# Expert biases of a hybrid decoder step: from bias matmuls to PSUM banks opened by ScalarE from broadcast rows

## The chip, the cores and the metric

The kernel runs on one core of a Trainium2 chip. The metric is the device time of one execution in microseconds. Before the change it is 1576.64 us, the median of 3 runs (1576.19 to 1577.05). Names of engines: PE is TensorE, PEld its weight loads, DVE is VectorE, ACT is ScalarE, POOL is GpSimd, SP is SyncE, whose queue issues the loads.

## What is computed

One step of a decoder layer for 512 prompt tokens and 8 sample tokens of width 1024: a mixer (mLSTM and window attention), then a mixture of 32 experts of which each token takes 4. The change touches the experts alone:

```
g = xb @ w_gate[e] + b_gate[e];  u = xb @ w_up[e] + b_up[e]
g = minimum(g, 7);  u = clip(u, -7, 7)
h = (u + 1) * (g * sigmoid(1.702 * g))
out = h @ w_down[e] + b_down[e]
```

All matrices are 1024 x 1024 in float32. The reference's blocks of 128 rows are only its way to group tokens by expert; a sum over the 4 experts of a token, weighted by the gates, gives the result.

## The kernel before

**Tiles.** Everything up to the router takes the first 395 us of the profiled span. After it comes a loop over the experts (one pass of 32, since no expert has more than `CAP` = 96 tokens; further passes are skipped by a branch). For an expert, at most 96 tokens are gathered (POOL, indirect DMA from `xhat_rows`, L648), transposed on PE, multiplied with the gate, up and down matrices, and added to `y_rows` in HBM by an accumulating indirect DMA (POOL, L656).

**Pieces.** Each expert's weights are 12 pieces of 1 MB: 0 to 3 are gate, 4 to 7 up, 8 to 11 down. A piece goes through a chain: SP loads it into one of 8 ring slots (L527); ACT rounds it to fp32r into one of 4 further slots (`round_piece`, L906); DVE writes the rest, weights minus rounded weights, over the loaded slot (`split`, L432); PE multiplies (`product`, L1567): 12 matmuls a piece, rounded times rounded, rounded weights times the rest of the tokens, rest of the weights times rounded tokens. SP loads piece k when piece k-8 has been used, ACT rounds piece k when piece k-4 has been used. The semaphore `pieces_used` tells both.

**Biases before.** `b_gate` and `b_up` of all experts stand in SBUF as 32 rows of high parts and 32 rows of low parts (`e_bias_r`), made once. POOL makes a selector (`picks`, L643) with a one in the expert's two rows, and `bias_rows_of` runs two matmuls 128x96x512 for the gate banks ps0 and ps1 ahead of piece 0, and two for the up banks ps2 and ps3 ahead of piece 4. They open the accumulation of these banks.

**Order of an expert.** No scheduler sets it: each engine's program is written out by hand, in the blocks of `hybrid_step`. PE: the list of the next expert's tokens (5 small matmuls), bias and pieces 0 to 3, bias and pieces 4 to 6, `transpose_h(0)`, piece 7, `transpose_rows` of the next expert's tokens (into ps6 and ps7), piece 8, `transpose_h(1)`, pieces 9 to 11. h is transposed back into ps0 and ps1. ACT and DVE turn the transposes into rounded and rest blocks `eX` (tokens) and `eH` (h): `round_blocks` and `rest_of_blocks`. The semaphores are `ex_ready`, `hhi_ready` and `hlo_ready`; `h_ready` says that half of h stands in `hrow`.

**After the last expert** the loop has run three pieces ahead. SP therefore loads 3 more gate pieces of expert 0 (L543), whose results are not used, and then reads `y_rows` back for the final norm.

Of the kernel before, what the change touches and what calls it, by code (L numbers as in the profile page):

```python
# [25 lines left out]
F32 = mybir.dt.float32  # L26
# [7 lines left out]
P = 128  # L34
# [90 lines left out]
def hybrid_step(nc, a, o):  # L125

    with ExitStack() as ctx:
# [71 lines left out]
        e_bias = [reg_t[:, 2960:3984], reg_c[:, 0:D]]  # L199
        e_bias_r = [split_view("reg_t", 4120, 2960, [P, D]), split_view("reg_c", 2304, 0, [P, D])]  # L200
        tmp_r = [split_view("reg_c", 2304, D, [64, D]), split_view("reg_z", NZ * TT, z0 + 3 * D, [64, D])]
        e_bias_tmp_r = [tmp_r[0][32:64, :], tmp_r[1][32:64, :]]
# [5 lines left out]
        pick = split_view("reg_p", 1536, 1280, [P, 2 * CAP])[:, :].rearrange("p (b n) -> p b n", b=2)  # L208
# [164 lines left out]
        bias_hi, bias_lo = sem("bias_hi"), sem("bias_lo")  # L373
# [10 lines left out]
        pick_ready, sg_ready, yrow_ready = sem("pick_ready"), sem("sg_ready"), sem("yrow_ready")  # L384
# [53 lines left out]
        def _(sp):  # L438
# [60 lines left out]
            for half in range(2):  # L499
                sp.dma_start(e_bias[0][32 * half:32 * half + 32, :], a["b_gate"][0]).then_inc(bias_rows_in, 16)  # L500
# [6 lines left out]
            for half in range(2):  # L507
                sp.dma_start(e_bias[1][32 * half:32 * half + 32, :], a["b_up"][0]).then_inc(bias_rows_in, 16)
# [4 lines left out]
                         ).then_inc(mixs_in, 16)  # L513

            def load_experts(base):
                with sp.Fori(0, NE // 2) as pair:
                    used = sp.snap(pair * (2 * N_PIECE) + base * N_PIECE)
                    for k in range(2 * N_PIECE):
# [7 lines left out]
                        alone(sp, pieces_used, used + (k + N_FIRST - RING + 1))  # L526
                        sp.dma_start(ring[:, slot_of(k), :].rearrange("p (c n) -> p c n", c=4 if m == 1 else 2),  # L527
# [18 lines left out]

            alone(sp, pieces_used, all_used)
# [10 lines left out]
        def _(pool):  # L558
# [75 lines left out]
            for m in range(2):  # L634
                pool.memset(e_bias_r[m][64:128, :].bitcast(F32), 0.0)
            pool.drain()
# [3 lines left out]

            def picks(u, e):

                pool.tensor_copy(pick[:, u, :], id64[:, e].to_broadcast([P, CAP])).then_inc(pick_ready, 1)  # L643
# [24 lines left out]
            picks(0, slice(0, 1))  # L668
            with pool.Fori(0, PASSES) as again:
                with pool.If(again * CAP < most):  # L670
                    with pool.Fori(0, NE // 2) as pair:
                        t = [pool.snap(again * NE + pair * 2 + k) for k in range(4)]
                        t8 = pool.snap(again * (8 * NE) + pair * 16)
                        for u in range(2):
                            alone(pool, ex_psum, t[u + 1])
                            gather(1 - u, t[u + 2])
                            picks(1 - u, bass.ds(pair * 2 + (u + 1), 1))
# [9 lines left out]
        def _(act):  # L687
# [205 lines left out]
            act.wait_ge(bias_rows_in, 16 * 7)  # L893
            for m in range(2):
                act.activation(e_bias_tmp_r[m], e_bias[m][32:64, :], ACT.Copy)
                act.activation(e_bias_r[m][0:32, :], e_bias[m][0:32, :], ACT.Copy).then_inc(bias_hi, 1)
# [25 lines left out]
            round_blocks(eX, 6, 0, 2).then_inc(xhi_ready, 1)  # L922
# [19 lines left out]

            with act.Fori(0, PASSES) as again:
                with act.If(again * CAP < most):
                    with act.Fori(0, NE // 2) as pair:
# [3 lines left out]
                        for u in range(2):  # L949
# [18 lines left out]
                            round_blocks(eX, 6, 0, 2).then_inc(xhi_ready, 1)  # L968
# [30 lines left out]
        def _(dve):  # L999
# [391 lines left out]
            for m in range(2):  # L1391
                dve.wait_ge(bias_hi, m + 1)
                raw, hi = e_bias[m][32:64, :], e_bias_tmp_r[m].bitcast(F32)
                dve.tensor_tensor(e_bias_r[m][32:64, :], raw, hi, ALU.subtract).then_inc(bias_lo, 1)
# [170 lines left out]
        def _(pe):  # L1565
# [338 lines left out]
            def transpose_h(q, t):  # L1904

                pe.wait_ge(h_ready, t * 2 + (q + 1))
                for c in range(4):
                    last = tr(ps[q][:, c * CAP:(c + 1) * CAP], hrow[0:CAP, (4 * q + c) * P:(4 * q + c + 1) * P], CAP)
# [115 lines left out]
```

## Time and profile before

| | |
|---|---|
| median of 3 runs | 1576.64 us |
| the profiled execution | 1576.4 us |
| its span, first to last instruction | 1574.6 us |
| PE busy | 1473.7 us, 94% of the span |
| DVE busy | 1284.3 us, 82% |
| ACT busy | 1048.9 us, 67% |
| HBM read | 445.24 MB |
| loads issued by SP | 1 MB each, median 5.8 to 7.8 us from issue to landing |

A busy share is an average over the span; the loop over experts lasts from about 395 to 1547 us, and what counts there is one expert's period. The rows below are from that loop unless they say otherwise. "DMA share" is the mean busy share of the core's 16 DMA engines; packets can overlap, so it can pass 1. The chain of waits is followed back from the last instruction; the time of a step in it says that nothing else released the next one later.

### The profile page before, as it was taken

The page shows a single profiled execution, that of the slowest core. Times are in us where ns is not written, and L with a number is a line of the kernel's source. Part 1 is how long each engine was busy: PE and PEld are TensorE (multiplying, and loading weights), DVE is VectorE, ACT ScalarE, POOL GpSimd, SP SyncE. Part 2 cuts the span into 40 slices and gives each one's busy share as a digit, 9 for nine tenths or more (in the row PEclk, how much of TensorE's full clock was granted, in tenths as well). Part 3 has the DMA queues.
Part 4 walks back from the last instruction along what each step waited for, and adds up shares of the span by engine and source line. Part 5 has one row for each costly group of instructions (what it writes and reads, how often), then busy time and mean ns, then how long its engine had stood idle before and what let it go on. Part 6 is the DMA issues. An engine that isn't in the chain of part 4 may idle for free.

```text
span 1574.6 us, 22062 instructions
## 1 busy us (share of the span) xinstructions
PE 1473.7 (94%) x7211; PEld 1054.1 (67%) x7211; DVE 1284.3 (82%) x1376; ACT 1048.9 (67%) x991; POOL 209.0 (13%) x190
## 2 busy tenths in 40 slices
PE   2899999893999999999999999999999999999993
PEld 1798864552677777777777777777777777777772
DVE  5234426646899999999999999999999999999996
ACT  3234421341777778777777878787778788777875
POOL 1000001100011211111111122111111111211110
PEclk9999999795999999999999999999999999999997
DMA  7521030334899999999999999999999999999994
GB/s 245 118 88 54 3 126 1 86 122 162 313 367 364 367 365 361 366 377 375 370 366 366 372 363 366 368 364 374 371 371 369 367 369 368 365 366 359 371 363 173
DMA packets 169527, 463.83 MB, mean 295 GB/s; under 512 B 13396, under 2 KB 27352, under 8 KB 169224
## 3 DMA queue, kind: packets, MB, share of 16 engines
q1 hardware_dynamic: 155336, 430.24, 73.3%
q0 software_dynamic: 7392, 21.50, 6.1%
q10 hardware_dynamic: 6768, 11.70, 2.6%
q8 instruction: 17, 0.28, 0.1%
q14 instruction: 14, 0.11, 0.0%
HBM read 445.24 MB, written 23.39 MB: 298 GB/s over the span
## 4 chain that ended last, share of the span: by engine, by line
PE 89%; DMA 4%; DVE 3%; ACT 2%; issue 1%; ACTq 1%; DVEq 0%; POOLq 0%; SPq 0%
PE ps L1567 84%; PE ps L1570 5%; DMA sc_bias<-reg_p 3%; DMA reg_p<-in_w_in 1%; DVE ring_r L432 0%; DMA reg_a<-xhat_rows,slot_tok 0%; DMA y_rows<-reg_a,slot_dst 0%; ACT reg_z L986 0%; ACT ring_r L737 0%; DVE ring L1171 0%; DMA ring<-y_rows 0%; DMA reg_x<-in_x_prompt 0%; DVE reg_z L1506 0%; DVE ring_r L1036 0%; ACT ring L708 0%
## 5 line engine op out<-in xcount | busy, mean ns | idle before, releaser
L1567 PE MATMUL ps<-ring_r,reg_z_r 128*96 128x512 f32 x4608 | 1098.7, 395 | 0.0
L1567 PEld LDWEIGHTS ps<-ring_r,reg_z_r 128*96 128x96 f32 x4608 | 737.8, 162 | 309.4
L432 DVE TENSOR_TENSOR ring_r<-ring,ring_r 128x2048 fp32r<-128x2048 f32 x387 | 875.1, 2287 | 43.2 <-ACT ring_r L906 42.2
L906 ACT ACTIVATE ring_r<-ring 128x2048 fp32r<-128x2048 f32 x387 | 738.8, 1915 | 152.2 <-PE ps L1567 149.1
L648 POOL DMA_INDIRECT reg_a<-xhat_rows,slot_tok x33 | 66.0, 2000 | 1033.5 <-DVE slot_tok L1450 1033.5
L1567 PE MATMUL ps<-reg_a_r,ring_r 128*128 128x260 f32 x576 | 113.3, 292 | 7.1 <-ACT reg_z L747 7.1
L917 ACT ACTIVATE reg_z_r<-ps 128x384 fp32r<-128x384 f32 x130 | 59.5, 484 | 88.5 <-PE ps L1570 88.5
L1567 PEld LDWEIGHTS ps<-reg_a_r,ring_r 128*128 128x128 f32 x576 | 93.8, 195 | 8.2 <-issue 8.2
L656 POOL DMA_INDIRECT y_rows<-reg_a,slot_dst x33 | 75.7, 2294 | 37.6 <-ACT reg_a L939 32.5
L747 ACT ACTIVATE reg_z<-ps 128x260 f32<-128x260 f32 x36 | 13.8, 387 | 89.5 <-PE ps L1567 78.2
L1462 DVE TENSOR_TENSOR reg_z_r<-ps,reg_z_r 128x384 fp32r<-128x384 f32 x130 | 68.6, 548 | 0.0
L1570 PE MATMUL ps<-ident,reg_x 96*128 96x96 f32 (+2 forms) x301 | 42.7, 268 | 12.8 <-DVE reg_c_r L1028 8.5
L1530 DVE TENSOR_SCALAR reg_x<-ps 96x512 f32<-96x512 f32 x64 | 43.7, 683 | 13.4 <-PE ps L1567 13.4
L1085 DVE SCALAR_TENSOR_TENSOR ring<-ps,ring 128x256 f32<-128x256 f32 (+1 forms) x32 | 12.4, 389 | 51.0 <-PE ps L1570 50.9
L1570 PEld LDWEIGHTS ps<-ident,reg_x 96*128 96x128 f32 (+2 forms) x301 | 36.3, 151 | 26.1 <-issue 10.0
L939 ACT ACTIVATE reg_a<-ps,slot_gate 96x512 f32<-96x512 f32 x66 | 41.3, 674 | 13.6 <-PE ps L1567 13.6
L1532 DVE SCALAR_TENSOR_TENSOR reg_x<-reg_x,reg_b 96x512 f32<-96x512 f32 x64 | 44.1, 689 | 4.8
L1567 PE MATMUL ps<-ring,reg_a 128*128 128x512 f32 (+1 forms) x96 | 46.2, 634 | 0.6 <-DVE reg_a L1257 0.6
L643 POOL CAST reg_p_r<-reg_t 128x96 fp32r (+1 forms) x33 | 46.0, 1393 | 0.1
L1524 DVE SCALAR_TENSOR_TENSOR reg_b<-ps,reg_b 96x512 f32<-96x512 f32 x64 | 41.1, 682 | 2.4
L1567 PE MATMUL ps<-reg_c_r,ring_r 128*128 128x260 f32 x144 | 41.8, 290 | 0.0
L956 ACT ACTIVATE reg_b<-ps,small 96x512 f32<-96x512 f32 x64 | 39.7, 670 | 0.0
(307 smaller groups left out, 999.5 us busy)
## 6 DMA issues: line engine op xcount, KB each, us to landing
ring<-in_w_gate SPq DMA_DIRECT2D x131, 1024.0 KB, 6.7
ring<-in_w_up SPq DMA_DIRECT2D x128, 1024.0 KB, 5.8
ring<-in_w_down SPq DMA_DIRECT2D x128, 1024.0 KB, 7.8
ring<-in_w_in SPq DMA_DIRECT2D x9, 1024.0 KB, 5.2
ring<-in_w_out SPq DMA_DIRECT2D x4, 1024.0 KB, 9.3
reg_x<-in_x_prompt SPq DMA_DIRECT2D x4, 512.0 KB, 4.8
ring<-in_x_prompt SPq DMA_DIRECT2D x4, 512.0 KB, 5.4
xhat_rows<-reg_b ACTq DMA_DIRECT2D x4, 512.0 KB, 3.3
```

What stands on the lines that cost most here:

```text
L432: return eng.tensor_tensor(rest_r(k), w, rounded_r(k).bitcast(F32), ALU.subtract)
L643: pool.tensor_copy(pick[:, u, :], id64[:, e].to_broadcast([P, CAP])).then_inc(pick_ready, 1)
L648: pool.indirect_dma_start(xg[0:CAP, u, :], None, xhat_rows[:, :], bass.IndirectOffsetOnAxis(slot_tok[0:CAP, u:u + 1], 0), bounds_check=TT ...
L656: pool.indirect_dma_start(y_rows[:, :], bass.IndirectOffsetOnAxis(slot_dst[0:CAP, u:u + 1], 0), yrow[0:CAP, u, :], None, compute_op=ALU.ad ...
L906: act.activation(rounded_r(k), ring[:, slot_of(k), :], ACT.Copy).then_inc(hi_ready, 1)
L917: last = act.activation(out[:, 0, 4 * q:4 * q + 4, :], ps[bank + q][:, 0:4 * CAP].rearrange("p (c n) -> p c n", c=4), ACT.Copy)
L939: last = act.activation(yrow[0:CAP, u, 512 * q:512 * q + 512], ps[4 + q][0:CAP, :], ACT.Copy, scale=slot_gate[0:CAP, u:u + 1])
L1462: last = dve.tensor_tensor(out[:, 1, 4 * q:4 * q + 4, :], ps[bank + q][:, 0:4 * CAP].rearrange("p (c n) -> p c n", c=4), out[:, 0, 4 * q:4 ...
L1530: dve.tensor_scalar(hrow[0:CAP, cs], ps[2 + q][0:CAP, :], LIMIT, -LIMIT, ALU.min, ALU.max)
L1532: dve.scalar_tensor_tensor(hrow[0:CAP, cs], hrow[0:CAP, cs], 1.0, eS[0:CAP, cs], ALU.add, ALU.mult).then_inc(h_ready, 1)
L1567: return pe.matmul(out, lhsT, rhs, start=start, stop=stop, skip_group_check=True)
L1570: return pe.transpose(out, in_, ident[0:k, 0:k])
```

## The change

For each expert, SP issues two more DMAs ahead of the expert's first piece: `b_gate[e]` and `b_up[e]`, each a row of 4 KB in HBM that is broadcast to 96 partitions of the tiles `e_bias`. ACT copies these tiles into the four PSUM banks (`open_banks`), two copies of 96x512 for the gate and two for the up banks, and PE accumulates on top of them. The bias matmuls, POOL's selectors and the making of the high and low bias rows are gone. So that ps0 to ps3 can be opened early, h is transposed into ps4 and ps7, the next expert's tokens are transposed before piece 7 instead of after it, and ACT's and DVE's work on `eX` is cut in two.

```diff
+            def load_e_bias(e):
+                sp.dma_start(e_bias[0], a["b_gate"][0][e, :].to_broadcast([CAP, D])).then_inc(e_bias_in, 16)
+                sp.dma_start(e_bias[1], a["b_up"][0][e, :].to_broadcast([CAP, D])).then_inc(e_bias_in, 16)
...
                         alone(sp, pieces_used, used + (k + N_FIRST - RING + 1))
+                        if k % N_PIECE == 0:
+                            load_e_bias(bass.ds(pair * 2 + k // N_PIECE, 1))
...
+            load_e_bias(slice(0, 1))
             alone(sp, pieces_used, all_used)
...
+            def open_banks(m):
+                for q in range(2):
+                    last = act.activation(ps[2 * m + q][0:CAP, :], e_bias[m][:, 512 * q:512 * q + 512], ACT.Copy)
+                last.then_inc(opened, 1)
+
+            act.wait_ge(e_bias_in, 32)
+            open_banks(0)
+            open_banks(1)
             with act.Fori(0, PASSES) as again:
...
                             act.wait_ge(hT_psum2, t0 * 2 + (2 * u + 1))
-                            round_blocks(eH, 0, 0, 1).then_inc(hhi_ready, 1)
-                            for n in range(10, 12):
-                                round_piece(k + n, p12, p48)
+                            round_blocks(eH, 4, 0, 1).then_inc(hhi_ready, 1)
                             act.wait_ge(ex_psum, t0 + u + 2)
-                            round_blocks(eX, 6, 0, 2).then_inc(xhi_ready, 1)
+                            round_blocks(eX, 6, 0, 1).then_inc(xhi_ready, 1)
+                            round_piece(k + 10, p12, p48)
+                            act.wait_ge(pieces_used, p12 + (N_FIRST + k + 8))
+                            round_blocks(eX, 6, 1, 2).then_inc(xhi_ready, 1)
+                            round_piece(k + 11, p12, p48)
+                            act.wait_ge(e_bias_in, t0 * 32 + (32 * u + 64))
+                            act.wait_ge(h_ready, t0 * 2 + (2 * u + 1))
+                            open_banks(0)
                             act.wait_ge(hT_psum2, t0 * 2 + (2 * u + 2))
-                            round_blocks(eH, 0, 1, 2).then_inc(hhi_ready, 1)
-                            for n in range(12, 15):
-                                round_piece(k + n, p12, p48)
+                            round_blocks(eH, 6, 1, 2).then_inc(hhi_ready, 1)
+                            round_piece(k + 12, p12, p48)
+                            act.wait_ge(h_ready, t0 * 2 + (2 * u + 2))
+                            open_banks(1)
+                            round_piece(k + 13, p12, p48)
+                            round_piece(k + 14, p12, p48)
...
-                            pe.wait_ge(pick_ready, t + 1)
-                            bias_rows_of(0, 0, u)
+                            pe.wait_ge(opened, t * 2 + 1)
                             for n in range(4):
                                 product(k + n, 0, eX, p12)
-                            pe.wait_ge(ybias_ready, NTILE)
-                            bias_rows_of(1, 2, u)
+                            pe.wait_ge(opened, t * 2 + 2)
                             for n in range(4, 7):
                                 product(k + n, 2, eX, p12)
+                            pe.wait_ge(yrow_ready, t + 1)
                             transpose_h(0, t)
+                            transpose_rows(1 - u, t8 + (16 if u == 0 else 32))
                             product(k + 7, 2, eX, p12)
-                            transpose_rows(1 - u, t8 + (16 if u == 0 else 32))
-                            pe.wait_ge(yrow_ready, t + 1)
                             pe.wait_ge(hlo_ready, t * 2 + 1)
                             product(k + 8, 4, eH, p12, opens=True)
+                            pe.wait_ge(ex_ready, t + 2)
                             transpose_h(1, t)
                             product(k + 9, 4, eH, p12)
```

On SP, at the border between two experts, the queue of loads reads before (down pieces of one expert, then gate pieces of the next; REGISTER_ALU and ISA rows are waits and address arithmetic):

```order
L527 DMA ring<-in_w_down 128x2x1024
L109 REGISTER_ALU
L527 ISA
L527 DMA ring<-in_w_gate 128x2x1024
L109 REGISTER_ALU
```

Here nothing but the wait for a free slot stands between two pieces. With the change it reads:

```order
L525 DMA ring<-in_w_down 128x2x1024
L109 REGISTER_ALU
L508 ISA
L508 DMA reg_t<-in_b_gate 96x1024
L509 DMA reg_c<-in_b_up 96x1024
L525 ISA
L525 DMA ring<-in_w_gate 128x2x1024
```

The two broadcasts stand in the same queue as the weights, between piece 11 of one expert and piece 0 of the next.

On ACT, in the second expert of a pair, from the first half of h (`reg_z_r6656` is eH, `reg_z_r5120` is eX, `ring_r0` a rounded piece) the order before is:

```order
L917 ACTIVATE reg_z_r6656_51<-ps0 128x384
L905 REGISTER_ALU
L906 ACTIVATE ring_r0_71<-ring 128x2048
L905 REGISTER_ALU
L906 ACTIVATE ring_r0_71<-ring 128x2048
L967 REGISTER_ALU
L917 ACTIVATE reg_z_r5120_50<-ps6 128x384
L917 ACTIVATE reg_z_r5120_50<-ps7 128x384
L969 REGISTER_ALU
L917 ACTIVATE reg_z_r6656_51<-ps1 128x384
```

Between the halves of h stand two rounded pieces and both halves of the next tokens. With the change, from the second half of the next tokens on, it is:

```order
L904 ACTIVATE reg_z_r5120_50<-ps7 128x384
L893 ACTIVATE ring_r0_66<-ring 128x2048
L967 REGISTER_ALU
L933 ACTIVATE ps0<-reg_t 96x512
L933 ACTIVATE ps1<-reg_t 96x512
L970 REGISTER_ALU
L904 ACTIVATE reg_z_r6656_51<-ps7 128x384
L890 REGISTER_ALU
L892 REGISTER_ALU
L893 ACTIVATE ring_r0_66<-ring 128x2048
L933 ACTIVATE ps2<-reg_c 96x512
L933 ACTIVATE ps3<-reg_c 96x512
```

The copies into ps0 and ps1, and the wait for the broadcast rows ahead of them, now stand in front of the second half of h, which PE needs for pieces 10 and 11.

## Rows read from the trace of the kernel before

**Rows 1.** the page: PE's row of part 1, the DMA row of part 2 (40 slices).

```profile
PE 1473.7 (94%) x7211; PEld 1054.1 (67%) x7211; DVE 1284.3 (82%) x1376; ACT 1048.9 (67%) x991; POOL 209.0 (13%) x190
...
DMA  7521030334899999999999999999999999999994
```

**Rows 2.** the chain of waits, 820 to 930 us: start us, us, what.

```profile
821.68 29.07 PE ps L1567 x129
850.76 0.33 PE ps L1570 x4
851.09 2.79 PE ps L1567 x12
...
857.66 29.09 PE ps L1567 x129
```

**Rows 3.** timeline of PE at an expert's start: start us, us, what.

```profile
829.83 0.51 PE L1567 MATMUL ps<-reg_t_r,reg_t_r 128*96 x5
830.20 0.69 PE L1567 MATMUL ps<-reg_t_r,reg_p_r 128*96 128x512 f32 x2
```

**Rows 4.** groups by shape, 600 to 1400 us: busy us, mean ns | idle before.

```profile
L1462 DVE TENSOR_TENSOR reg_z_r<-ps,reg_z_r 128x384 fp32r<-128x384 f32 x92 | 48.6, 548 | 0.0
...
L1530 DVE TENSOR_SCALAR reg_x<-ps 96x512 f32<-96x512 f32 x45 | 30.8, 683 | 9.2 <-PE ps L1567 9.2
...
L939 ACT ACTIVATE reg_a<-ps,slot_gate 96x512 f32<-96x512 f32 x44 | 27.5, 674 | 9.4 <-PE ps L1567 9.4
...
L959 ACT ACTIVATE reg_b<-reg_b,small 96x1024 f32<-96x1024 f32 x22 | 25.4, 1154 | 1.5
```

**Rows 5.** windows: stretch, length, busy us of PE PEld DVE ACT POOL, PEclk, DMA share, GB/s.

```profile
811.00:823.00 12.00, 12.00 (x64) 8.72 (x63) 11.42 (x15) 9.23 (x9) 0.00 (x0) 1.00 1.03 415
823.00:837.00 14.00, 14.00 (x66) 9.89 (x65) 13.73 (x13) 11.74 (x10) 3.14 (x3) 1.00 1.01 351
837.00:847.00 10.00, 10.00 (x45) 7.02 (x44) 8.83 (x6) 8.23 (x7) 2.60 (x1) 1.00 1.02 310
847.00:859.00 12.00, 12.00 (x64) 8.68 (x63) 11.45 (x15) 9.20 (x9) 0.00 (x0) 1.00 1.03 415
859.00:873.00 14.00, 14.00 (x66) 9.90 (x65) 13.73 (x12) 10.37 (x8) 3.38 (x2) 1.00 1.01 374
873.00:883.00 10.00, 10.00 (x45) 7.00 (x44) 8.62 (x6) 8.23 (x7) 2.61 (x2) 1.00 1.03 328
883.00:895.00 12.00, 12.00 (x64) 8.70 (x63) 11.42 (x14) 9.22 (x9) 0.00 (x0) 1.00 1.03 414
895.00:909.00 14.00, 14.00 (x66) 9.90 (x65) 13.70 (x12) 11.76 (x10) 3.19 (x3) 1.00 0.99 357
909.00:919.00 10.00, 10.00 (x45) 7.02 (x44) 8.82 (x6) 8.23 (x7) 2.55 (x1) 1.00 1.01 334
```

**Rows 6.** windows, ahead of the loop, while five pieces are queued at once.

```profile
369.00:381.00 12.00, 2.36 (x9) 1.91 (x9) 7.56 (x32) 0.22 (x1) 1.46 (x2) 0.50 1.04 394
```

**Rows 7.** DMA issues, 140 to 340 us, and a window of the landing norm row.

```profile
ring<-in_norm SPq DMA_DIRECT2D x1, 512.0 KB, 7.7
...
228.00:229.00 1.00, 1.00 (x8) 0.76 (x7) 1.00 (x2) 0.00 (x0) 0.00 (x0) 1.00 1.00 406
```

**Rows 8.** the page's DMA issues: KB each, median us to landing.

```profile
ring<-in_w_gate SPq DMA_DIRECT2D x131, 1024.0 KB, 6.7
```

**Rows 9.** timelines of ACT, PE and SP at the loop's start.

```profile
397.76 1.28 ACT L948 ACT_TABLE_LOAD   x1 [9.63 <-issue]
...
397.19 13.04 PE L1567 MATMUL ps<-ring_r,reg_z_r 128*96 128x512 f32 x48
...
402.05 8.68 SPq L527 DMA_DIRECT2D ring<-in_w_down  x4
```

**Rows 10.** timeline of SP, and the chain of waits, at the loop's end.

```profile
1517.34 8.69 SPq L527 DMA_DIRECT2D ring<-in_w_down  x4
...
1541.22 5.56 PE ps L1567 x24
```

More of the change, by code:

```diff
@@ L197, in hybrid_step @@
         id64 = reg_t[:, 3990:3990 + NE + 1]
[L199 to L202, printed above, removed]
+        e_bias = [reg_t[0:CAP, 2960:3984], reg_c[0:CAP, 0:D]]
         b_down = reg_w[:, 1024:2048]
@@ L372, in hybrid_step @@
         late_in, bias_rows_in = sem("late_in"), sem("bias_rows_in")
-        bias_hi, bias_lo = sem("bias_hi"), sem("bias_lo")
+        e_bias_in, opened = sem("e_bias_in"), sem("opened")
         onehot_ready, list_psum, slots_ready = sem("onehot_ready"), sem("list_psum"), sem("slots_ready")
@@ L383, in hybrid_step @@
         lo_ready = sem("lo_ready")
[L384 removed]
+        sg_ready, yrow_ready = sem("sg_ready"), sem("yrow_ready")
         h_ready, hT_psum2, hhi_ready, hlo_ready = sem("h_ready"), sem("hT_psum2"), sem("hhi_ready"), sem("hlo_ready")
@@ L498, in _ @@
             sp.dma_start(fn_bc, a["final_norm"].rearrange("(a n) -> a n", a=1).to_broadcast([P, D])).then_inc(late_in, 16)
-            for half in range(2):
-                sp.dma_start(e_bias[0][32 * half:32 * half + 32, :], a["b_gate"][0]).then_inc(bias_rows_in, 16)
             sp.wait_ge(state_out, 16 * 3)
@@ L506, in _ @@
             sp.wait_ge(kc_psum, NB)
-            for half in range(2):
-                sp.dma_start(e_bias[1][32 * half:32 * half + 32, :], a["b_up"][0]).then_inc(bias_rows_in, 16)
             sp.wait_ge(*datt_ready)
@@ L633, in _ @@
             pool.drain()
-            for m in range(2):
-                pool.memset(e_bias_r[m][64:128, :].bitcast(F32), 0.0)
-            pool.drain()
             pool.memset(b_down_r[96:128, :].bitcast(F32), 0.0)
@@ L667, in _ @@
             gather(0, 1)
-            picks(0, slice(0, 1))
             with pool.Fori(0, PASSES) as again:
@@ L892, in _ @@
             xhat_to_rows(3)
[L893 to L896, printed above, removed]
+            act.wait_ge(bias_rows_in, 16 * 3)
             act.activation(b_down_tmp[64:96, :], b_down[64:96, :], ACT.Copy)
@@ L921, in _ @@
             act.wait_ge(ex_psum, 1)
-            round_blocks(eX, 6, 0, 2).then_inc(xhi_ready, 1)
+            round_blocks(eX, 6, 0, 2).then_inc(xhi_ready, 2)
             act.wait_ge(gateT_psum, 1)
@@ L1390, in _ @@
             dve.memset(route_r[:, :, :, 1].bitcast(F32), 1.0)
[L1391 to L1394, printed above, removed]
             dve.wait_ge(b3_hi, 1)
@@ L1498, in _ @@
             one_hot(1, slice(1, 2))
-            dve.wait_ge(xhi_ready, 1)
+            dve.wait_ge(xhi_ready, 2)
             rest_of_blocks(eX, 6, 0, 2).then_inc(ex_ready, 1)
@@ L1536, in _ @@
                                     dve.wait_ge(hhi_ready, t * 2 + 1)
-                                    rest_of_blocks(eH, 0, 0, 1).then_inc(hlo_ready, 1)
-                                rest_of_piece(k + 9 + q, p12)
-                            dve.wait_ge(xhi_ready, t + 2)
-                            rest_of_blocks(eX, 6, 0, 2).then_inc(ex_ready, 1)
+                                    rest_of_blocks(eH, 4, 0, 1).then_inc(hlo_ready, 1)
+                                    dve.wait_ge(xhi_ready, t * 2 + 3)
+                                    rest_of_blocks(eX, 6, 0, 1)
+                                    rest_of_piece(k + 9, p12)
+                            dve.wait_ge(xhi_ready, t * 2 + 4)
+                            rest_of_blocks(eX, 6, 1, 2).then_inc(ex_ready, 1)
+                            rest_of_piece(k + 10, p12)
                             dve.wait_ge(yrow_ready, t + 1)
@@ L1544, in _ @@
                             dve.wait_ge(hhi_ready, t * 2 + 2)
-                            rest_of_blocks(eH, 0, 1, 2).then_inc(hlo_ready, 1)
+                            rest_of_blocks(eH, 6, 1, 2).then_inc(hlo_ready, 1)
                             for n in range(11, 15):
@@ L1907, in transpose_h @@
                 for c in range(4):
-                    last = tr(ps[q][:, c * CAP:(c + 1) * CAP], hrow[0:CAP, (4 * q + c) * P:(4 * q + c + 1) * P], CAP)
+                    last = tr(ps[4 + 3 * q][:, c * CAP:(c + 1) * CAP], hrow[0:CAP, (4 * q + c) * P:(4 * q + c + 1) * P], CAP)
                 last.then_inc(hT_psum2, 1)
-            def bias_rows_of(m, bank, u):
-                for q in range(2):
-                    mm(ps[bank + q][0:CAP, :], pick[:, u, :], e_bias_r[m][:, 512 * q:512 * q + 512], stop=False)
             def product(k, bank, x, p12, opens=False):
```

6 lines of the change are left out of this document (removed).

## The prediction

> **What bounds the kernel now.** I read the page first: PE is busy for 94% of the span, and the DMA engines for nine tenths of nearly every slice from the loop on [rows 1]. Two resources are near full, so a share of the span decides nothing, and I went to the chain of waits inside the loop. There it is all PE: one expert starts at 821.68 and the next at 857.66, a period of 35.98 us, and no step in it belongs to another engine or to a transfer [rows 2]. PE is the bound, and the 32 periods are 1151 of the 1576 us.
>
> How near is the second resource? The windows cut three experts into three stretches [rows 5]. In the first 12 us the DMA engines move 415 GB/s; in the next 14 us 351, 374 and 357, mean 361; in the last 10 us 310, 328 and 334, mean 324. That makes 4.98 + 5.05 + 3.24 = 13.27 MB an expert. The last stretch is the one with the accumulating scatter and gathered rows beside the weights, and its share stays above 1.02, so I read its low rate as cost, not as idleness. The middle stretch is different: SP may only load when PE has used a piece, the queue has just worked off its backlog, and a load that is issued into an empty queue leaves a gap before its first bytes. So the DMA engines' spare time lies there.
>
> **Part 1: bias matmuls off PE (gain).** Four matmuls of 96x512 go. The first row of the chain has 129 matmuls in 29.07 us, ten pieces of 12, the list of 5 and the four of the biases; a piece alone is 2.79 us [rows 2]. The list takes 830.20 - 829.83 = 0.37 us [rows 3]. So the biases cost 29.07 - 27.85 - 0.37 = 0.85, say 0.9 us, and PE's own work falls to 35.1 us an expert. The transposes only move, and cost the same where they land. If PE stays the bound, 32 x 0.9 = 28.8 us go.
>
> **Part 2: the copies on ACT.** Four copies of 96x512 from SBUF to PSUM an expert. No row shows this; the nearest are 674 ns for 96x512 out of PSUM, and half of the 1154 ns for 96x1024 inside SBUF, 577 ns [rows 4]. I take 0.62 us each, 2.5 us an expert (2.3 to 2.7). ACT is busy 9.23 + 11.74 + 8.23 = 29.2 of 36 us [rows 5]; 31.7 fits in 35.1. DVE's work only changes its order: 11.42 + 13.73 + 8.83 = 34.0 us, which also fits, with 1.1 us to spare. POOL loses its selectors, which nobody waited for. These cost nothing while they stay inside the period.
>
> **Part 3: the broadcasts on the DMA queue (cost).** This is what I think decides. Each expert now brings 2 x 96 rows of 4 KB = 0.79 MB into the queue of the weights. The source is one row, but every partition's copy moves through the DMA engines: when the row of `norm2` was broadcast to 128 partitions, 512 KB, behind a 1 MB load, the window shows 406 GB/s, no better and no worse than weights [rows 7]. At 406 GB/s the two broadcasts cost 1.94 us. Bounds: 1.9 at 415, and 2.4 at the 324 of the last stretch [rows 5].
>
> Against it stands the idle time of the middle stretch. With a queue that is never empty that stretch would run at a rate between 394 GB/s (five pieces queued, mostly up pieces with their 2 KB rows) [rows 6] and 415 [rows 5]. At 405, between the two because the stretch holds both kinds, the idle time is 14 x (1 - 361/405) = 1.5 us; at 394 it is 1.2, at 415 it is 1.8. So the transfers of an expert need 36.0 - 1.5 = 34.5 us before the change, and 34.5 + 1.9 = 36.4 us after it (36.0 to 37.2 from the bounds). PE needs 35.1. **The DMA engines become the bound, at a longer period than PE has now.**
>
> [...]
>
> **The sum, as a stream of loads.** The ring is full when the loop starts, and the first new load is issued at 402.05 [rows 9]. The start slips: ACT enters its loop at 397.76, PE its first product at 397.19 [rows 9]; now PE waits for the first copies, which come after ACT has read the count, so about 397.5 + 1.2 = 398.7, 1.5 us later. The stream starts at 403.5 plus about 2 us to first bytes. It holds 376 pieces, 31.33 experts, at 34.5 us: 1081 us; and 31 pairs of broadcasts, 60 us. The last piece lands at 1546.6. (The same sum for before, at 36.0 an expert, gives 1532; the last load was issued at about 1526 [rows 10] and took some 7 us.)
>
> The end has one more term. ACT waits for the broadcasts of a 33rd expert before it rounds the second half of the last h, and these stand behind the three unused gate pieces: 3 x 2.5 + 1.9 = 9.5 us after the last piece has landed, 1556.1. Then copies 1.2, rounding and rest 1.0, and PE's last two pieces 5.56 [rows 10]: 1563.9. Before, these ended at 1541.22 + 5.56 = 1546.8. That is 17 us later. The scatter, the reload and the final norm follow as they do now. I take 15, since ACT's way out of the loop then runs partly beside PE's last pieces, and the sum is no finer than that. The profiled execution took 1576.4 us, 0.2 under the median of the runs, so the forecast is 1576.4 + 15 = **1591 us**.
>
> **Rivals.**
>
> *A: PE stays the bound, faster.* If the queue could carry 14.06 MB in 35.1 us, 401 GB/s over the whole period, the time is 1576.4 - 28.8 + 1.5 = 1549. For it: 415 GB/s over 12 us on end. Against it: no expert's mean is above 372, and the last stretch would have to rise from 324 to above 370, with the same gathers in it. Chance 0.12. It decides as soon as the idle time is above 2.8 us where I have 1.5. [...]
>
> *B: the two cancel.* If the spare time is 1.8 us and every gap closes, the transfers need 36.1 and the sum falls by 13 us, to 1578; a little less work in the end gives the time of before. Chance 0.10 for a result within 0.2%, about 3 us, the least that a measurement of this kernel can tell from none. Between A and B lies 0.04 more.
>
> *C: new waits, slower with a queue that copes.* PE now waits for the rest of both halves of the next tokens (`ex_ready`) before `transpose_h(1)`, since both use ps7. After piece 7 DVE has half of h to make, 2 x 0.69, and 0.55 for the rest block [rows 4]: 1.9 us, under piece 8's 2.79. If DVE comes 0.9 us late, because the rest of a piece stands in front, the cover is gone and PE loses up to 1.4 us an expert: period 36.5, time 1549 + 45 = 1594. It would show as PE waiting for DVE with loads that still land early. Chance 0.08.
>
> **The numbers.** Forecast 0.66; with C, slower by over 0.2% is 0.74. Within 0.2% 0.10, faster 0.16. The bounds of the period, 36.0 and 37.2, give about 31 x (-0.4) = -12 and 31 x 0.8 = +25 around 1591, 1579 to 1616. I cut the top to 1613, since both upper bounds together are unlikely, and draw the low end down to 1566 for part of A.
>
> **What would show it.** Right: from issue to landing a gate piece takes 12 to 16 us instead of 6.7 [rows 8], because the queue is never empty (8 slots x 36.4/12 = 24 us for a slot's round, less some 8 to 12 from landing to used); windows of the middle stretch at 395 to 410 GB/s instead of 361, the whole period at about 386; an expert's period of 36.4; PE idle for about 1.3 us an expert, mostly ahead of piece 10 or 0; ACT's rounding waits for loads; and the chain of waits has DMA steps inside the loop. At the end PE stands still for some 7 us more than elsewhere ahead of piece 10 of the last expert. Wrong: a period of 35.1 with loads that land in under 8 us (A), or PE's waits ended by DVE (C).

## The result and the profile after

The changed kernel takes 1729.62 us (median of 4 runs, 1717.69 to 1749.15) beside 1576.85 us for the kernel before: a ratio of 1.0939, 95% interval 1.0899 to 1.0978. One of the four runs, that of 1749.15, lies 1.8% above the fastest, counts as a slow run and is not in the ratio; the median of the other three is 1721.41 us, and it is what other runs are compared with below. That is 145 us slower. The forecast was 1591 us, slower by 15. The direction was right and the size was ten times too small. The profiled execution took 1721.4 us, 145.0 more than the one before; the sums below explain these 145.

The page of the changed kernel: part 1, then the DMA and GB/s rows of part 2, the shares of the chain in part 4 by engine, and the DMA issues of part 6 (KB each, median us from issue to landing).

```profile
PE 1493.3 (87%) x7083; PEld 1051.6 (61%) x7083; DVE 1285.1 (75%) x1374; ACT 1109.4 (65%) x1119; POOL 173.4 (10%) x155
...
DMA  7511030358999999999999999999999999999993
GB/s 239 118 56 50 3 115 19 117 189 287 369 363 356 355 348 344 339 339 338 336 341 343 345 347 355 354 339 353 345 358 348 335 348 343 347 342 335 363 345 115
...
PE 52%; DMA 33%; ACT 5%; DVE 4%; issue 2%; DVEq 1%; ACTq 1%; SPq 1%; POOLq 0%
...
ring<-in_w_gate SPq DMA_DIRECT2D x131, 1024.0 KB, 18.4
ring<-in_w_up SPq DMA_DIRECT2D x128, 1024.0 KB, 14.2
ring<-in_w_down SPq DMA_DIRECT2D x128, 1024.0 KB, 16.1
reg_t<-in_b_gate SPq DMA_DIRECT2D x33, 384.0 KB, 8.5
reg_c<-in_b_up SPq DMA_DIRECT2D x33, 384.0 KB, 17.2
```

A gate piece lands after 18.4 us instead of 6.7 [rows 8]: the queue is never empty, as forecast. (The two bias loads count on one semaphore, 16 each. So the 8.5 us of `in_b_gate` is the time at which half of the completions of both are in, and 17.2 us the time of the last.) But the rate did not rise with the queue. Windows of 600 to 1400 us, the kernel before and then the change (columns as in [rows 5]):

```profile
600.00:1400.00 800.00, 800.00 (x3764) 568.96 (x3763) 753.11 (x627) 633.37 (x490) 129.06 (x66) 1.00 1.01 369
```

```profile
600.00:1400.00 800.00, 717.30 (x3223) 499.41 (x3222) 663.68 (x551) 595.80 (x511) 90.07 (x38) 0.97 1.02 345
```

The DMA engines are as busy in both (1.01 and 1.02), and they move less per us with the change. At 345 GB/s the 14.06 MB of an expert (13.27 and 0.79) take 40.75 us. The loss is not spread evenly over an expert. These two windows follow the broadcasts that are issued at 808:

```profile
811.00:823.00 12.00, 10.72 (x56) 7.39 (x55) 11.78 (x13) 8.21 (x8) 0.00 (x0) 1.00 1.03 275
823.00:835.00 12.00, 9.21 (x37) 6.07 (x36) 8.24 (x8) 9.26 (x10) 0.00 (x0) 0.86 1.02 382
```

For 12 us the queue moves 275 GB/s at a share of 1.03, and then 382 again. The next expert shows the same (290 from 852 to 864, 384 in the 12 us after).

The chain of waits of the changed kernel, 800 to 900 us (start us, us, what), agrees. It is [rows 2] no longer:

```profile
808.40 16.78 DMA reg_c<-in_b_up
...
825.73 0.58 ACT ps L933
826.31 0.42 ACT reg_z_r L904
...
826.75 0.57 DVE reg_z_r L1462
...
827.44 21.67 PE ps L1570 x89
...
849.76 16.81 DMA reg_c<-in_b_up
```

From broadcast to broadcast it takes 849.76 - 808.40 = 41.36 us here. The steps close a circle: SP may issue the broadcasts when PE has used a piece; the second one has landed 16.8 us later, behind weights that are queued ahead of it and at the low rate of the window above; ACT waits for both, copies the gate's rows into the banks and only then rounds the second half of h; PE does pieces 10, 11 and the next five and so lets SP issue the next ones. The GB/s row falls from 369 to about 345 within some six slices of 43 us, and stays about there. The broadcasts of an expert at 808.0 and of the last one at 1620.2 lie 20 experts apart: 40.6 us each. 31 x (40.6 - 36.0) = 143 us, and that is the 145 but for the ends.

The end came as forecast. SP and PE of the changed kernel at the loop's end (timelines: start us, us, what):

```profile
1663.45 3.47 SPq L541 DMA_DIRECT2D ring<-in_w_gate  x3
1666.97 0.52 SPq L508 DMA_DIRECT2D reg_t<-in_b_gate  x1
```

```profile
1685.47 8.44 PE L1570 MATMUL ps<-ring_r,reg_z_r 128*96 128x512 f32 x24 [8.74 <-DVE reg_z_r L1462]
```

The 33rd bias load stands behind the three unused gate pieces, and PE stands still for 8.74 us ahead of piece 10. Its last two pieces take 8.44 us where they took 5.56 [rows 10].

### The profile page after: what moved, and what is told of

It reads as the page before. It is cut to its first block, busy times and chain, and to the rows that moved or that the text cites. A ratio compares the mean times of both kernels' runs of the same rounds, so it can differ in the third digit from the quotient of the medians.

```text
span 1719.6 us, 22214 instructions
## 1 busy us (share of the span) xinstructions
PE 1493.3 (87%) x7083; PEld 1051.6 (61%) x7083; DVE 1285.1 (75%) x1374; ACT 1109.4 (65%) x1119; POOL 173.4 (10%) x155
## 3 DMA queue, kind: packets, MB, share of 16 engines
q1 hardware_dynamic: 162536, 455.67, 76.2%
## 4 chain that ended last, share of the span: by engine, by line
PE 52%; DMA 33%; ACT 5%; DVE 4%; issue 2%; DVEq 1%; ACTq 1%; SPq 1%; POOLq 0%
PE ps L1570 48%; DMA reg_c<-in_b_up 17%; DMA ring<-in_w_up 10%; PE ps L1573 4%; DMA ring<-in_w_down 3%; DMA sc_bias<-reg_p 2%; DVEq L1531 1%; ACT ring_r L893 1%; DVE reg_z_r L1462 1%; ACT reg_b L955 1%; ACT ps L933 1%; DMA reg_p<-in_w_in 1%; ACT reg_z_r L904 0%; DVE reg_x L1530 0%; DVE reg_x L1532 0%
## 5 line engine op out<-in xcount | busy, mean ns | idle before, releaser
L1570 PE MATMUL ps<-ring_r,reg_z_r 128*96 128x512 f32 x4608 | 1121.2, 402 | 43.6 <-DVE reg_z_r L1462 41.2
L1570 PEld LDWEIGHTS ps<-ring_r,reg_z_r 128*96 128x96 f32 x4608 | 752.5, 165 | 371.2 <-issue 56.8
L1573 PE MATMUL ps<-ident,reg_x 96*128 96x96 f32 (+2 forms) x301 | 46.6, 284 | 96.8 <-DVE reg_x L1532 68.0
L1573 PEld LDWEIGHTS ps<-ident,reg_x 96*128 96x128 f32 (+2 forms) x301 | 33.8, 157 | 123.4 <-issue 90.5
L648 POOL DMA_INDIRECT y_rows<-reg_a,slot_dst x33 | 88.0, 2666 | 54.6 <-ACT reg_a L926 45.1
L933 ACT ACTIVATE ps<-reg_t 96x512 f32<-96x512 f32 x66 | 36.8, 588 | 46.0 <-DMA reg_c<-in_b_up 36.6
L1573 PE MATMUL ps<-ident,reg_a 96*128 96x96 f32 x264 | 33.9, 283 | 7.4 <-DMA reg_a<-xhat_rows,slot_tok 7.4
## 6 DMA issues: line engine op xcount, KB each, us to landing
ring<-in_w_gate SPq DMA_DIRECT2D x131, 1024.0 KB, 18.4
reg_c<-in_b_up SPq DMA_DIRECT2D x33, 384.0 KB, 17.2
```

What stands on the lines that cost most here:

```text
L648: pool.indirect_dma_start(y_rows[:, :], bass.IndirectOffsetOnAxis(slot_dst[0:CAP, u:u + 1], 0), yrow[0:CAP, u, :], None, compute_op=ALU.ad ...
L933: last = act.activation(ps[2 * m + q][0:CAP, :], e_bias[m][:, 512 * q:512 * q + 512], ACT.Copy)
L1570: return pe.matmul(out, lhsT, rhs, start=start, stop=stop, skip_group_check=True)
L1573: return pe.transpose(out, in_, ident[0:k, 0:k])
```

## Experiments

In every short diff "-" is the kernel named and "+" the experiment. Rates and windows are of 600 to 1400 us in each kernel. From a rate follows an expert's period as its bytes over the rate, and from that, less the 34.5 us of the prediction for transfers before, the price of the bias loads.

### No broadcasts in the loop: what does the rest of the change do?

```diff
-                        if k % N_PIECE == 0:
-                            load_e_bias(bass.ds(pair * 2 + k // N_PIECE, 1))
...
+            load_e_bias(slice(0, 1))
             load_experts(0)
...
-                            act.wait_ge(e_bias_in, t0 * 32 + (32 * u + 64))
```

All experts get the biases of expert 0 here; copies, transposes and order are the change's.

> The changed kernel without the broadcasts in the loop: the rows of expert 0 are loaded once ahead of it, and all experts use them, so the biases are those of expert 0 (that part of the computation is changed). Copies, transposes and their order stay. If the loads alone cost the time (theories on the source row, on the volume, on the 96 partitions alike): PE is the bound again at 35.1 us an expert, total near 1549, loads land in under 8 us. If the new order of copies and transposes costs it (waits between ACT, DVE and PE): the time stays above 1600.

1546.84 us, ratio 0.9813 (0.9792 to 0.9833). Window of the run without the broadcasts:

```profile
600.00:1400.00 800.00, 800.00 (x3764) 569.12 (x3763) 768.70 (x638) 693.03 (x594) 124.33 (x46) 1.00 1.02 378
```

PE is never idle, the period is 35.05 us (28.17 + 0.99 + 5.56 + 0.33 in the chain). Four copies an expert on ACT, the moved transposes and the halved work on `eX` cost nothing. This removes rival C, and shows that parts 1 and 2 of the prediction were right. All of the loss hangs on the broadcasts and on ACT's wait for them.

### The same broadcasts on the kernel before

In every second expert they stand one piece earlier here, before piece 11 (`k` is 23) instead of before piece 0.

```diff
+            def load_unused(e):
+                sp.dma_start(reg_w[0:CAP, 0:D], a["b_gate"][0][e, :].to_broadcast([CAP, D])).then_inc(unused_in, 16)
+                sp.dma_start(reg_w[0:CAP, D:2 * D], a["b_up"][0][e, :].to_broadcast([CAP, D])).then_inc(unused_in, 16)
...
+                        if k in (12, 23):
+                            load_unused(bass.ds(pair * 2 + k // N_PIECE, 1))
```

> The kernel before, with the same two broadcasts an expert into a part of SBUF that nobody reads in the loop (reg_w); biases still by matmul, old order of transposes and no copies. If the loads alone cost the time: period about 41 as in the changed kernel, total 1700 to 1725. If the cost comes from the wait of ACT for them or from the new order: period about 36.4, total near 1590.

1704.35 us, ratio 1.0811 (1.0790 to 1.0831). Nobody reads these tiles, so no wait is added, and the broadcasts alone cost 127 us.

```profile
600.00:1400.00 800.00, 742.45 (x3362) 517.06 (x3361) 675.99 (x560) 565.91 (x439) 141.96 (x59) 0.97 1.02 350
```

At 350 GB/s, 14.06 MB take 40.2 us. The circle of waits in the chain above is thus not the cause. It is how the slow queue shows. The changed kernel is 17 us longer than this run; 31 x (40.6 - 40.2) = 12 of them are the period, and this run has no bias load at the end for PE to wait for.

### Distinct source rows

```diff
-                sp.dma_start(e_bias[0], a["b_gate"][0][e, :].to_broadcast([CAP, D])).then_inc(e_bias_in, 16)
+                sp.dma_start(e_bias[0], a["w_gate"][0][e, 0:CAP, :].rearrange("e p n -> (e p) n")).then_inc(e_bias_in, 16)
```

The up rows likewise. The banks are opened with weight rows, so the biases are left out.

> The two broadcasts read 96 different rows of 4 KB (the first 96 rows of the expert's gate and up matrices) instead of one row 96 times; same bytes, same destination, same queue, the values added as biases are wrong ones. Theory of the single source row: packets go back to 159 to 165 ns, period about 36.4 us, total about 1591. Theory of the volume, or of the 96 partitions: time stays near 1721, period 41.2, packets near 300 ns while the rows are loaded.

1724.84 us, ratio 1.0914 (1.0879 to 1.0949), 343 GB/s. With one row read 96 times it was 1721.41 us and 345 GB/s, so that is not what costs.

### 128 partitions instead of 96

```diff
-        e_bias = [reg_t[0:CAP, 2960:3984], reg_c[0:CAP, 0:D]]
+        e_bias = [reg_t[:, 2960:3984], reg_c[:, 0:D]]
...
-                sp.dma_start(e_bias[0], a["b_gate"][0][e, :].to_broadcast([CAP, D])).then_inc(e_bias_in, 16)
+                sp.dma_start(e_bias[0], a["b_gate"][0][e, :].to_broadcast([P, D])).then_inc(e_bias_in, 16)
```

> The row is broadcast to 128 partitions instead of 96, so 1.05 MB an expert instead of 0.79, 8 partitions for each of the 16 DMA engines, as the norm2 row was. Theory of the 96 partitions (6 an engine do not match the layout of the 128): faster than 1721 although more is moved, period near 37. Theory of the single source row, or of the volume: slower, by a third of the broadcasts' cost, 6.7 x 1/3 = 2.2 us an expert, 1721 + 70 = 1790.

1613.52 us, ratio 1.0238 (1.0216 to 1.0260). A third more bytes, and 108 us less:

```profile
600.00:1400.00 800.00, 768.53 (x3546) 541.31 (x3545) 726.22 (x606) 654.69 (x565) 99.59 (x42) 0.99 1.03 386
```

14.32 MB at 386 GB/s are 37.1 us, and 37.1 - 34.5 = 2.6 us for 1.05 MB. By bytes at the 406 GB/s of [rows 7] it would be 2.58. The sum of the prediction, 34.5 + 2.58, holds to a tenth here; and the row that it took its price from was a transfer to 128 partitions. For the change, 40.6 - 34.5 = 6.1 us for 0.79 MB. The 34.5 is an estimate, but it can't be much too low: the run without broadcasts moved its 13.27 MB in 35.05 us. With 35.05 in its place the prices are 2.0 and 5.5 us, their least.

### Smaller transfers: three of 32 rows, 64 and 32 rows

```diff
-                sp.dma_start(e_bias[0], a["b_gate"][0][e, :].to_broadcast([CAP, D])).then_inc(e_bias_in, 16)
-                sp.dma_start(e_bias[1], a["b_up"][0][e, :].to_broadcast([CAP, D])).then_inc(e_bias_in, 16)
+                for m, name in enumerate(("b_gate", "b_up")):
+                    for part in range(3):
+                        sp.dma_start(e_bias[m][32 * part:32 * part + 32, :], a[name][0][e, :].to_broadcast([32, D])
+                                     ).then_inc(e_bias_in, 16)
```

> The changed kernel, with each 96-row broadcast issued as three of 32 rows (2 rows for each of the 16 DMA engines, where one of 96 gives 6). The same 0.79 MB to the same places. [...]

And one of 64 and one of 32 rows:

```diff
-                    for part in range(3):
+                    for p0, rows in ((0, 64), (64, 32)):
```

> The changed kernel, with each 96-row broadcast issued as one of 64 rows (4 rows an engine) and one of 32 (2 rows an engine). [...] If three of 32 is slow and this is faster, the price follows the rows per engine of one DMA, fewer being dearer; if this is the slower one, it is the count of 4 rows that matters.

1753.08 us, ratio 1.1106 (1.1052 to 1.1161), and 1746.20 us, ratio 1.1101 (1.1054 to 1.1147); both at 336 GB/s. For both I expected 1590 to 1605 us if only six rows an engine (96 over 16 in the mean) were an unlucky number, and 1700 us or more if everything but 128 rows were dear. The first fell. What remained: 128 rows are special, or the place of the rows is. (The two have more transfers for the same bytes, so what the number of transfers adds is not separated.)

### The place alone: 64 rows at partitions 0 to 63 or at 32 to 95

Rows at 128 partitions were cheap, and 96, 64 + 32 and three times 32 rows from partition 0 on were all dear. Either the number of rows or their place can make them so. Two runs with the same number, 64, at two places separate these. I expected 1610 to 1680 us with partitions 0 to 63 and 1576 to 1585 us with 32 to 95, from an assumption on which DMA engine writes which rows; no run shows it. In the kernel with unread loads:

```diff
-                sp.dma_start(reg_w[0:CAP, 0:D], a["b_gate"][0][e, :].to_broadcast([CAP, D])).then_inc(unused_in, 16)
+                sp.dma_start(reg_w[32:96, 0:D], a["b_gate"][0][e, :].to_broadcast([64, D])).then_inc(unused_in, 16)
```

or `reg_w[0:64, 0:D]`, and `b_up` likewise.

> The kernel before, plus two broadcasts an expert that nobody reads, each of 64 rows of 4 KB (0.52 MB an expert), to partitions 0 to 63. [...] Rival R (only a full 128 rows is cheap, wherever they lie): the same as with partitions 32 to 95. Rival B (bytes alone, 1.3 us as in the half change): 1576 to 1580 us.

> As the run with partitions 0 to 63, but the same two broadcasts of 64 rows go to partitions 32 to 95: same bytes, same rows an engine, same number of packets. [...] Rival R: the same as with partitions 0 to 63, 1610 us or more.

Partitions 0 to 63: 1682.34 us, ratio 1.0686 (1.0657 to 1.0714). Partitions 32 to 95: 1578.23 us, ratio 1.0016 (1.0003 to 1.0029). The windows, in this order:

```profile
600.00:1400.00 800.00, 742.52 (x3408) 516.23 (x3407) 683.46 (x564) 574.27 (x445) 152.69 (x60) 0.99 1.01 348
```

```profile
600.00:1400.00 800.00, 800.00 (x3764) 568.71 (x3763) 752.60 (x626) 634.18 (x491) 135.52 (x66) 1.00 1.03 382
```

The same bytes, count and shape, 32 partitions further on, and 104 us apart. At 348 GB/s 13.79 MB are 39.6 us, 5.1 for the two loads. At 382 PE is never idle, and the loads fit into what the queue had to spare, so this run bounds their price and does not measure it. In the records of SP's 4 KB packets (of weights and of broadcasts alike, 600 to 1400 us), one in eight takes over 220 ns with the rows at 0 to 63 and one in 25 with the rows at 32 to 95, about as in the kernel before (one in 26); their means are 185 and 168 ns. So the destination decides. Of the two times that I expected, 1578 us lies in its range, and 1682 us lies 2 us above the range of the other.

The records do not tell which engine writes which partition, so two forecasts that came near do not show the assumption behind them. Two things in the records bear on the cause. First, the slow packets come together: of those over 220 ns, 69% in the change and 46% with the rows at 0 to 63 run while at least 15 of them are under way at once, and 7% with the rows at 32 to 95. So nearly all 16 engines are slow at the same time. Had the engines unequal shares of the bytes, I would expect the opposite, some idle and the packets no longer than before; but with the change fewer than 15 packets are under way in only 2.7% of the window, against 6.0% in the kernel before. Second, each load has 16 completions in the trace. For a weight load whose records are complete, the last completion comes 4.9 us after the fifteenth with the rows at 0 to 63 (median of 121 loads), and 0.07 us after it with the rows at 32 to 95 (165 loads). Why one part falls behind stays open. Rows for 96 partitions that begin at partition 32 were not tried either.

### Half of the change

Gate bias by a broadcast to 128 partitions, up bias by two matmuls as before. The core of the edit:

```diff
-                sp.dma_start(e_bias[1], a["b_up"][0][e, :].to_broadcast([CAP, D])).then_inc(e_bias_in, 16)
...
-                            pe.wait_ge(opened, t * 2 + 2)
+                            bias_rows_of(1, 2, u)
```

> Half of the change: the gate's bias is broadcast, to 128 rows (0.52 MB an expert), and copied into the banks by ACT; the up bias comes from two matmuls as before the change. By the model of the prediction with the price that the 128-row run showed (2.6 us for 1.05 MB, so 1.3 for half): transfers need 34.5 + 1.3 = 35.8 us, PE 35.05 + 0.45 = 35.5; period 35.8 us and 1565 to 1575 us, that is 2 to 12 us faster than before. If the 128-row broadcast is free while there is idle time in the queue, the period is 35.5 and the time 1560. Rival: the wait for the broadcast at the border and the queue's burst cost as in the 128-row run whatever the bytes: 1590 or more.

1576.32 us, ratio 1.0000 (0.9990 to 1.0010), a miss by 1 us over the top of what I expected. Where no transfer is late the chain shows a period of 35.51 us, but at 385 GB/s 13.79 MB need 35.8, and DMA steps such as `939.61 13.27 DMA ring<-in_w_down` take 11% of the span (4% in the kernel before, nearly all of it ahead of the loop). With two resources within 1% of each other, the gain of one is lost in waits for the other; that is my reading of the chain, and no run separates it.

### No bytes at all: POOL spreads the rows

```diff
-                sp.dma_start(e_bias[0], a["b_gate"][0][e, :].to_broadcast([CAP, D])).then_inc(e_bias_in, 16)
+                sp.dma_start(bias_row[0], a["b_gate"][0][e, :]).then_inc(e_bias_in, 16)
...
+            def spread_bias():
+                for m in range(2):
+                    pool.partition_broadcast(e_bias[m], bias_row[m], channels=CAP).then_inc(spread, 1)
...
                             alone(pool, rows_out[1 - u], t8 + 16)
+                            alone(pool, e_bias_in, again * (NE * 32) + pair * 64 + (32 * u + 64))
+                            spread_bias()
```

> The changed kernel, but SP loads only the two rows (4 KB each) into partition 0, and POOL spreads each over 96 partitions inside SBUF; ACT's copies and PE's order are the change's. 0.79 MB an expert leaves the queue. If the DMA bytes are all that costs, the time is that of the run without broadcasts in the loop, 1547 us, at a period of 35.05 us. [...] A POOL that takes over 5 us a spread would show as ACT waiting for POOL.

1577.73 us, ratio 1.0002 (0.9993 to 1.0012). The chain, 848 to 856 us, and POOL's timeline:

```profile
848.11 1.01 PE ps L1583 x12
849.14 0.50 ACT reg_z_r L914
...
850.14 3.21 DVE ring_r L429
...
855.23 0.55 PE ps L1583 x4
855.78 28.17 PE ps L1580 x125
```

```profile
847.88 2.30 POOL L664 PARTITION_BROADCAST reg_t<-reg_c  x1 [9.89 <-DMA reg_c<-in_b_up]
850.04 1.30 POOL L664 PARTITION_BROADCAST reg_c<-reg_c  x1
```

While POOL spreads, a split on DVE (L429) takes 3.21 us instead of 2.29, and it stands just where PE waits for DVE: the period is 35.83 us instead of 35.05. That the spread holds DVE up is what these times show; by what, no run shows. The next two runs move the spread.

```diff
-                        if k % N_PIECE == 0:
-                            load_e_bias(bass.ds(pair * 2 + k // N_PIECE, 1))
+                        if k % N_PIECE == 9:
+                            alone(sp, opened, sp.snap(pair * 4 + base * 2 + (2 if k == 9 else 4)))
+                            load_e_bias(bass.ds(pair * 2 + 1 if k == 9 else (pair * 2 + 2) % NE, 1))
```

> As the run in which POOL spreads the two rows, but SP loads them before piece 9 instead of before piece 0 of the next expert, so that they land some 8 us earlier and POOL's 3.4 us fall into the stretch before h is formed, where DVE works off its queue, instead of right behind the first transposes of h, where PE waits for DVE. In that run the period was 35.83 us, and one split of 3.21 us instead of 2.29 stood on the chain just there. Theory C (place of the contention): the 0.9 us leave the chain, DVE's total of some 34.7 us fits, and the period falls to 35.1 to 35.3 us: 1548 to 1556 us. Rival T (total): DVE has no room for it wherever it lies, since its work then arrives late at h by the same 0.9 us; period 35.7 or more, 1572 us or more.

1570.13 us, ratio 0.9947 (0.9928 to 0.9965), a miss: 14 us above the range of Theory C and 2 us below that of T. POOL did not start earlier, since the spread stood behind its wait for the scatter:

```profile
847.43 1.30 POOL L665 PARTITION_BROADCAST reg_t<-reg_c  x1 [8.07 <-DMA y_rows<-reg_a,slot_dst]
```

In the last run the row loads stand before piece 5, and the spread before POOL's gather and scatter:

```diff
+                            alone(pool, e_bias_in, again * (NE * 32) + pair * 64 + (32 * u + 64))
+                            spread_bias()
                             alone(pool, ex_psum, t[u + 1])
                             gather(1 - u, t[u + 2])
```

> As the run with the rows loaded before piece 9, but they are loaded before piece 5, and POOL spreads them ahead of its gather and its scatter instead of behind the wait for its scatter to finish. In the run before this one that wait held the spread until 847.4 us, so it fell behind the forming of h again, one split of 3.21 us stood on the chain in every second expert, and the period was about 35.7 us. Now the spread should begin some 9 to 11 us after the second transposes of h, while PE works on gate pieces 2 to 4 and DVE has nothing but splits for 20 us. Theory C: period 35.1 to 35.3 us, 1547 to 1556 us, no split of more than 2.5 us on the chain. Rival T (DVE's total is what costs): the same 35.6 to 35.8 us, 1568 to 1577 us, with splits of 2.3 us on the chain in front of h.

1550.37 us (5 runs, 1548.73 to 1552.31), ratio 0.9830 (0.9810 to 0.9849): 27 us faster than the kernel before, with every expert's own biases. Window, and the chain for one expert:

```profile
600.00:1400.00 800.00, 799.90 (x3753) 566.83 (x3752) 786.15 (x638) 690.50 (x592) 195.26 (x92) 1.00 1.03 377
```

```profile
809.89 28.17 PE ps L1581 x125
838.06 0.99 PE ps L1584 x12
839.06 5.56 PE ps L1581 x24
844.62 0.33 PE ps L1584 x4
```

The period is 35.05 us, the floor that the run without broadcasts had shown. DVE's extra work is the same in the first and the last of the three runs, a mean split of 2363 and 2360 ns between 600 and 1400 us (2289 in the half change), that is 0.9 us an expert. Its place differs, and that brings the period from 35.83 to 35.05 us, 31 x 0.78 = 24 us. The rest of the 27 us lies at the end of the loop: in the first of the three runs PE stands still for 3.27 us ahead of the last two pieces, since the last row loads stand behind the unused pieces, and in the last run it does not. DVE is now busy for 786 of 800 us; there is next to nothing left to hide behind.

## Why the prediction was wrong

**Right: what bounds, and part 1.** PE was the bound before, with the DMA engines close behind. The forecast of 35.1 us for PE's own work without bias matmuls was met with 35.05 as soon as the broadcasts were gone.

**Right: part 2.** The copies took 588 and 580 ns (estimate 620, from [rows 4]) and cost nothing. In the run without broadcasts ACT is busy 693 of 800 us, 30.4 us an expert.

**Wrong, and the step that failed: the price of the broadcasts in part 3, 1.94 us an expert, where 6.1 was measured.** "Every partition's copy moves through the DMA engines" was right: SP's queue moved 455.67 MB where it had moved 430.24 (part 3 of the two pages), 25.4 more, which are 33 times 0.79 MB less the 0.5 MB of bias tables that the change no longer loads. And "no better and no worse than weights" was read from the norm row [rows 7], a transfer to all 128 partitions. For 128 partitions it is right, 2.6 us for 1.05 MB. The change writes 96, and there 0.79 MB cost 6.1 us, three times the forecast and far beyond the upper bound of 2.4. That bound came from the last stretch of [rows 5], the slowest rate of weights beside gathers: a bound on the rate, when the shape of the destination was the unknown. No row showed a load to fewer than 128 partitions in the weights' queue while weights moved, so the bound above should have been an order wider. The error is 6.1 - 1.94 = 4.2 us, and 31 x 4.2 = 129 us of the 130 us between 1591 and the profiled 1721.4.

**Right as far as shown: the transfers before, 34.5 us.** The price of 2.6 us above was taken from this number, so it does not confirm it. What does is that 34.5 plus the bytes at 406 GB/s gives the 37.1 us of the 128-partition run. Rival A fell with that run too: its rate over whole experts was 386 GB/s, not the 401 that A needed. The gap before a load's first bytes, by which the prediction put the idle time in the middle stretch, shows where the queue of the kernel before is empty: a piece is issued at 402.05 [rows 9], and the windows after it (columns as in [rows 5]) are

```profile
402.00:403.00 1.00, 1.00 (x6) 0.73 (x5) 0.76 (x1) 1.00 (x2) 0.85 (x1) 1.00 0.00 0
403.00:404.00 1.00, 1.00 (x6) 0.71 (x5) 1.00 (x1) 1.00 (x1) 0.00 (x0) 1.00 0.54 57
404.00:405.00 1.00, 1.00 (x6) 0.66 (x5) 1.00 (x2) 0.29 (x2) 0.00 (x0) 1.00 0.98 352
```

The first packet of 4 KB starts at 403.08, 1.0 us after the issue, and the rate is up 2 us after it; the sum has about 2 us to first bytes.

**Two slips in the rivals.** A's "no expert's mean is above 372" does not fit [rows 5], where the second expert has 415, 374 and 328 GB/s in 12, 14 and 10 us, 375 in the mean. In C, 1.9 + 0.9 = 2.8 us stand against the 2.79 us of piece 8, so the loss of "up to 1.4 us" follows from none of its terms. Neither changes the forecast.

**Partly wrong: the signs.** DMA steps in the chain and ACT waiting for loads were seen. Landing went beyond the 12 to 16 us (18.4 measured). PE idles for (800 - 717.3) / 800 x 40.6 = 4.2 us an expert where 1.3 stood, and most of it ahead of the first transposes of h (L1573), not ahead of piece 10 or 0. From the waits of 600 to 1400 us:

```profile
PE ps L1573 <- DVE reg_x L1532: 47.7, 20, 4.2
PE ps L1570 <- DVE reg_z_r L1462: 24.1, 15, 3.1
```

(us in total, times, longest.) The 386 GB/s over a period were seen in the 128-partition run and not in the change, at 345. That pair, a full queue and a falling rate, is what my list of signs had no case for.

**The ends.** The start did not slip: the first product starts at 396.19, against 397.19 [rows 9], because ACT copies the gate rows (394.94 to 396.05) before it enters its loop; the 1.5 us of the forecast did not come. The stop ahead of piece 10 at the end was 8.74 us, 6 more than the 2.79 elsewhere, where "some 7" more stood.

**What PE lost besides.** PE's 24 matmuls after a stop take longer: 7.36 us from 827.44 on, after 2.79 us of idleness, where they take 5.56. Windows of the changed kernel, that stretch and the next, and the stretch after the 8.74 us stop:

```profile
827.00:831.00 4.00, 3.56 (x9) 2.41 (x10) 3.96 (x3) 3.39 (x4) 0.00 (x0) 0.59 1.03 399
831.00:835.00 4.00, 4.00 (x21) 2.82 (x21) 3.45 (x3) 3.45 (x3) 0.00 (x0) 0.99 1.01 353
```

```profile
1686.00:1690.00 4.00, 4.00 (x11) 2.65 (x10) 4.00 (x3) 3.39 (x4) 0.00 (x0) 0.50 0.00 0
```

The granted clock is 0.59 behind the first stop and 0.50 behind the second. The trace's records of it have two levels, 0.5 and 1.0, so it is the lower one for most or all of these windows. In the 4 us after them it is 0.99 (831 to 835) and 0.84 (1690 to 1694). The mean PE time of an expert became 717.3 / 800 x 40.6 = 36.4 us instead of 35.05. Since the queue was the bound, this probably lengthened the circle in the chain and not the time: the kernel with unread loads has nearly the same rate, 350 GB/s, without ACT's wait.

## What to carry to other kernels

Price a transfer by a row that has its shape in partitions too, not only its bytes and its queue; where no such row exists, the bound above is open. Beside this stream of weights the loads to 128 partitions cost their bytes' worth, 2.6 us for 1.05 MB, and the smaller ones to 96 partitions 6.1 us; with 64 rows at partition 32 the kernel took 1578 us, with 64 at partition 0 1682. A full queue whose GB/s fall while its share stays (369 to 345 at 1.01 and 1.02) is the sign. Where the last 1% between two engines decides, look for the moment at which the contended work runs: with the same spread by POOL the kernel gained nothing behind the transposes (1577.73 us) and 27 us in front of the gather (1550.37), some 24 of them by the place.

## What was unexpected of the hardware

- Loads of 64 rows of 4 KB, two an expert, cost 5.1 us at partitions 0 to 63 (1682 us) and stay hidden at 32 to 95 (1578 us). Splitting 96 rows into smaller transfers made it worse (336 GB/s instead of 345), not better.
- The price falls on the weights beside them as well. 4 KB packets take 170 ns in the mean before the change and 192 after it, over all that is in the queue, and one in five takes over 220 ns. Four in five of those over 220 ns start 3 to 18 us after an expert's broadcasts are issued.
- POOL's spread of a 4 KB row and DVE's work in SBUF hold each other up in either direction. From the run with the loads before piece 9, timelines of POOL and of DVE:

```profile
848.59 3.90 POOL L665 PARTITION_BROADCAST reg_c<-reg_c  x1
```

```profile
847.49 1.63 DVE L1543 SCALAR_TENSOR_TENSOR reg_x<-reg_x,reg_b 96x512 f32<-96x512 f32 x1
849.05 2.27 DVE L429 TENSOR_TENSOR ring_r<-ring,ring_r 128x2048 fp32r<-128x2048 f32 x1
```

The spread at 847.43 takes 1.30 us, and DVE's instruction beside it 1.63 us instead of 0.69. The next spread takes 3.90 us instead of 1.30, and the split beside it keeps its 2.27.
